# Down product: a staging ring of four pairs, sums one half ahead, and a transpose taken one and two halves later

**Profile.** The page is one execution under the profiler, slowest core; times in us unless marked ns, Lnnn a source line. Parts: engine busy times, 40 slices in busy tenths (PEclk is TensorE's granted clock), DMA queues, the critical chain, the costliest instruction groups (busy, mean ns, idle before and its releaser), DMA issues.

```text
span 2133.7 us, 28450 instructions
## 1 busy us (share of the span) xinstructions
PE 2111.3 (99%) x9793; PEld 1741.2 (82%) x9793; DVE 1650.4 (77%) x2191; ACT 1265.4 (59%) x1714; POOL 65.7 (3%) x39
## 2 busy tenths in 40 slices
PE   9999999999999999999999999999999999999999
PEld 8888888888888888777888888888888888878787
DVE  5775567788888888867767777776888888888887
ACT  6676656555655565555556677665565556556554
POOL 1111000000000000000010101000000000000000
PEclk9999999999999999999999999999999999999999
DMA  8786457666676766645576878676766676666654
GB/s 279 226 223 207 165 182 220 198 217 207 200 223 205 219 205 210 194 158 178 182 228 211 239 216 252 216 226 197 217 204 222 195 229 200 218 206 189 206 189 138
DMA packets 334442, 442.54 MB, mean 207 GB/s; under 512 B 133936, under 2 KB 136720, under 8 KB 334352
## 3 DMA queue, kind: packets, MB, share of 16 engines
q1 hardware_dynamic: 333936, 441.31, 66.2%
q0 software_dynamic: 320, 0.02, 0.0%
q10 hardware_dynamic: 96, 0.03, 0.0%
HBM read 408.27 MB, written 2.10 MB: 192 GB/s over the span
## 4 chain that ended last, share of the span: by engine, by line
PE 91%; DVE 6%; ACT 2%; issue 1%; ACTq 0%; DVEq 0%
PE work L1870 16%; PE work L1872 16%; PE work L1871 16%; PE acc L1870 13%; PE acc L1872 13%; PE acc L1871 13%; DVE w_lo L1434 3%; PE work L2036 1%; ACT w_hi L1169 1%; PE work L2074 1%; DVE xT_lo L1815 1%; DVE sums L1447 0%; PE work L1986 0%; PE work L2047 0%; DVE sums L1452 0%
## 5 line engine op out<-in xcount | busy, mean ns | idle before, releaser
L1169 ACT ACTIVATE w_hi<-raw 128x1024 fp32r<-128x1024 f32 x756 | 763.9, 1025 | 450.3 <-PE work L1872 334.6
L1434 DVE TENSOR_TENSOR w_lo<-raw,w_hi 128x1024 fp32r<-128x1024 f32 x756 | 882.8, 1179 | 130.4 <-ACT w_hi L1169 124.9
L1870 PE MATMUL work<-w_hi,xT_hi 128*128 128x512 f32 x1636 | 639.9, 391 | 17.2 <-DVE xT_lo L1815 17.2
L1872 PE MATMUL work<-w_hi,xT_lo 128*128 128x512 f32 x1636 | 638.2, 390 | 0.0
L1871 PE MATMUL work<-w_lo,xT_hi 128*128 128x512 f32 x1636 | 638.0, 390 | 0.0
L1870 PEld LDWEIGHTS work<-w_hi,xT_hi 128*128 128x128 f32 x1636 | 308.1, 188 | 87.1 <-issue 20.8
L1872 PEld LDWEIGHTS work<-w_hi,xT_lo 128*128 128x128 f32 x1636 | 307.9, 188 | 64.4
L1871 PEld LDWEIGHTS work<-w_lo,xT_hi 128*128 128x128 f32 x1636 | 308.2, 188 | 63.6
L1870 PE MATMUL acc<-w_hi,xT_hi 128*128 128x512 f32 (+1 forms) x858 | 334.0, 389 | 0.5 <-DVE w_lo L1434 0.5
L1872 PE MATMUL acc<-w_hi,xT_lo 128*128 128x512 f32 (+1 forms) x858 | 330.7, 385 | 0.0
L1871 PE MATMUL acc<-w_lo,xT_hi 128*128 128x512 f32 (+1 forms) x858 | 330.7, 385 | 0.0
(11 more groups left out here) (176 smaller groups left out, 1767.1 us busy)
## 6 DMA issues: line engine op xcount, KB each, us to landing
raw<-in_ffn_w_down_dram SPq DMA_DIRECT2D x176, 512.0 KB, 5.0
raw<-in_ffn_w_gate_dram SPq DMA_DIRECT2D x160, 512.0 KB, 3.8
raw<-in_ffn_w_up_dram SPq DMA_DIRECT2D x160, 512.0 KB, 4.7
raw<-in_odd_w_in_dram SPq DMA_DIRECT2D x48, 1024.0 KB, 5.6
raw<-in_even_w_in_dram SPq DMA_DIRECT2D x32, 1024.0 KB, 6.0
raw<-in_even_w_out_dram SPq DMA_DIRECT2D x16, 1024.0 KB, 5.1
raw<-in_odd_w_out_dram SPq DMA_DIRECT2D x16, 1024.0 KB, 6.7
bias<-in_bias_dram SPq DMA_DIRECT2D x24, 384.0 KB, 3.8
```

Source lines behind the costliest of these rows:

```text
L1169: act.activation(w_hi[:, s, 0:out], src, ACT.Copy).then_inc(hi_ready, 1)
L1434: dve.tensor_tensor(w_lo[:, s, 0:out], src, w_hi[:, s, 0:out].bitcast(F32), ALU.subtract).then_inc(lo_ready, 1)
L1870: pe.matmul(out_ps, x_hi, wh, start=start, stop=False)
L1872: return pe.matmul(out_ps, x_lo, wh, start=False, stop=stop)
```

**Timings so far.**

| what | value |
|---|---|
| time, median of 3 runs (lowest, highest) | 2135.53 us (2132.86, 2136.28) |
| the profiled execution: time, span | 2135.69 us, 2133.7 us |
| TensorE busy | 2111.3 us (99%) |
| VectorE busy | 1650.4 us (77%) |
| ScalarE busy | 1265.4 us (59%) |
| mean granted TensorE clock | 0.998 |
| DMA | 207 GB/s mean |

**Reference program.**

```python
D_MODEL, SEQ, DEPTH = 2048, 256, 2
D_FF = 5632
def swiglu(h, w_gate, w_up, w_down):
    return (jax.nn.silu(h @ w_gate) * (h @ w_up)) @ w_down
...
    for i in range(DEPTH):
        ...
        h = rmsnorm(x, ffn_norm[i])
        x = x + swiglu(h, ffn_w_gate[i], ffn_w_up[i], ffn_w_down[i])
```

**Modification.** The staging ring grows from two pairs to four (`STAGED`), so that a pair can be staged up to two pairs before its use. Its high and its low part are now written in the same half, and nothing is staged during a seven; the count `taken` of pairs used is kept apart from the count `kt` of pairs staged. The sums of weight blocks and their wait stand one half earlier. The hidden chunks that end the previous product are taken at pairs 4 and 11 of the first pass (before: in half 0 and at pair 9). In the second pass the nine mix steps are spread over halves 0 to 11. In layer 0 TensorE transposes x in halves 13 and 16; ScalarE takes the result one half later and VectorE two (before: all three in halves 10 and 12). The sevens stand at every fourth pair for the most part, with three instead of four in the second pass. Left out of the diff: the entries of the new steps and of the new argument of `mix`, `STAGED` for 2 in the slot of `stage_low`, and the same new wait `n.taken.value(1)` in the two other kinds of half.

```diff
@@ -41,10 +41,13 @@
 SEVENS = tuple((FIRST_K + i) % len(BODY) for i, of in enumerate(BODY) if of == "seven")
 DOWN_PAIRS = 22
-DOWN_SEVENS = ((7, 11, 14, 18, 21), (8, 12, 15, 18))
+DOWN_SEVENS = ((6, 10, 14, 18, 21), (10, 14, 18))
 DOWN = tuple(tuple("seven" if q in at else "last" if (p, q) == (1, DOWN_PAIRS - 1) else "eight"
                    for q in range(DOWN_PAIRS)) for p, at in enumerate(DOWN_SEVENS))
-HIDDEN_WORDS, HIDDEN_MERGE = 5, 9
+HIDDEN_MERGE, HIDDEN_WORDS, HIDDEN_LAST = 4, 7, 11
+STAGED = 4
+SECOND_MIX = (0, 1, 2, 4, 5, 6, 7, 9, 11)
+FIRST_TURN = 13
 def ends_of_use(body):
...
@@ -264,7 +268,7 @@
         xT_hi = sb("xT_hi", [P, KT, SEQ], F32R)
         xT_lo = sb("xT_lo", [P, KT, SEQ], F32R)
         x = sb("x", [P, MT, D], F32)
-        stage_hi, stage_lo = (t[:, 2 * FIRST_K:2 * FIRST_K + 4, :] for t in (xT_hi, xT_lo))
+        stage_hi, stage_lo = (t[:, 2 * FIRST_K:2 * FIRST_K + 2 * STAGED, :] for t in (xT_hi, xT_lo))
         with ExitStack() as s1:
             sums = sb("sums", [P, 4, NB], F32, s1)
             hT = sb("hT", [P, FK, SEQ], F32, s1)
...
@@ -485,6 +489,19 @@
                 n.xT.c += 1
                 n.on_pe.c += 1
+            def turn_early(step):
+                j = 0 if step < 3 else 1
+                if step in (0, 3):
+                    e.turn(j, n.x.c - 1 + j)
+                if step in (1, 4):
+                    e.turn_high(j)
+                if step in (2, 5):
+                    e.turn_low(j)
+                    n.xT.c += 1
+                    n.on_pe.c += 1
             def norm_b(t):
                 e.norm_b(t)
                 n.norm.c += 1
...
@@ -696,9 +713,9 @@
                             make_sums(i, 3, 1 if i == 0 else 0)
                         if i == 2:
                             e.hidden_words()
-                        if i == 3 and not more:
-                            stage_high(0)
-                            stage_low(0)
+                        if i >= 2 and not more:
+                            stage_high(i - 2)
+                            stage_low(i - 2)
                     seven(0)
                     eights((5, 6), PARTS["seven"][:AHEAD], middle)
...
@@ -735,8 +752,7 @@
                             closes = p == 0 and q == DOWN_PAIRS - 1
                             if closes and i == 2:
                                 e.direct_out(1, 0)
-                            ahead = dict(hi=kinds[h + AHEAD], lo=kinds[h + AHEAD - 1], staged=(n.kt.c - 1) % 2 if i == 0 else staged, begins=i == 0)
-                            staged = ahead["staged"]
+                            ahead = dict(hi=kinds[h + AHEAD], lo=kinds[h + AHEAD - 1], staged=n.taken.c % STAGED, begins=i == 0)
                             if what == "seven":
                                 half(part=i, layer=layer, first=q == sevens[0], last=q == sevens[-1], closes=closes, **ahead)
                             elif what == "last":
...
@@ -751,34 +767,39 @@
                             if what == "last" and i == 0:
                                 down_residual(2)
                             events(q, h, h - begin[sevens[-1]] - len(PARTS["seven"]))
+                            following = n.kt.c - DOWN_PAIRS * (2 * layer + p)
+                            stages = what != "seven" and following <= q + 1 + i and p * DOWN_PAIRS + following < 2 * DOWN_PAIRS
+                            if stages:
+                                stage_high(following % DOWN_PAIRS)
                             for v in sevens:
                                 to = h - begin[v]
                                 if to in (-6, -5, -4):
                                     e.down_forms(to + 6, v)
-                                if to in (-4, -3, -2):
-                                    since = begin[v] - 1 - max([begin[u] + len(PARTS["seven"]) for u in sevens if u < v], default=0)
-                                    make_sums(to + 4, since, 1 if to == -4 else 0)
+                                if to in (-5, -4, -3):
+                                    since = begin[v] - 2 - max([begin[u] + len(PARTS["seven"]) for u in sevens if u < v], default=0)
+                                    make_sums(to + 5, since, -to - 3)
                                 if to == -3:
                                     e.form_high()
                                 if to == -2:
                                     e.form_low()
                                     n.form.c += 1
-                            if i < 2 and (p, q) != (1, DOWN_PAIRS - 1):
-                                (stage_high, stage_low)[i]((q + 1) % DOWN_PAIRS)
+                            if stages:
+                                stage_low(following % DOWN_PAIRS)
+                        n.taken.c += 1
                 def first_pass(q, h, after):
                     if h < 8:
-                        tail(FB - 2, h)
+                        mix(h, turning=1)
+                    if h % 2 == 0 and q in (HIDDEN_MERGE, HIDDEN_LAST) and n.hT.c % FB:
+                        take_hidden(n.hT.c % FB)
                     if (q, h % 2) == (HIDDEN_WORDS, 0):
                         e.hidden_words()
-                    if q == HIDDEN_MERGE and n.hT.c % FB:
-                        take_hidden(FB - 1)
                 def second_pass(q, h, after):
-                    if h < 9:
-                        mix(h, (0, layer))
-                    if layer == 0 and h in (10, 12):
-                        xT(1, h // 2 - 5, n.x.c - 2 + h // 2 - 4, pair=h // 2 - 3)
+                    if h in SECOND_MIX:
+                        mix(SECOND_MIX.index(h), (0, layer))
+                    if layer == 0:
+                        turn_early(h - FIRST_TURN)
                     if 0 <= after < 4:
                         for i in ((0,), (1,), (2, 3), (4, 5))[after]:
                             e.mix_last(i)
...
@@ -1381,11 +1404,11 @@
                 if i == 2:
                     act.activation(hid[:, 1, :], work[3][:, :], ACT.Copy).then_inc(direct_free, 1)
-            def mix(i, out):
+            def mix(i, out, turning):
                 n = e.n
                 if i == 0:
-                    act.wait_ge(wordsT_loaded, n.hT.value(unit=16))
+                    act.wait_ge(wordsT_loaded, n.hT.value(turning, unit=16))
                     act.wait_ge(half_used, n.half.value(-1))
                     act.activation(shared[:, 0, :], one_g, ACT.Copy).then_inc(one_out, 1)
                 if i in (2, 4) and out is None:
...
@@ -1409,7 +1432,7 @@
             def stage_high(q):
                 n = e.n
-                s = 2 * (n.kt.c % 2)
+                s = 2 * (n.kt.c % STAGED)
                 act.wait_ge(hT_ready, n.hT.value())
                 act.wait_ge(half_used, n.half.value(-1))
                 act.activation(stage_hi[:, s:s + 2, :], hT[:, 2 * q:2 * q + 2, :], ACT.Copy).then_inc(shi_ready, 1)
...
@@ -1920,7 +1943,7 @@
                 if first_sets:
                     pe.wait_ge(acc_free[1], n.sets[1].value())
                 if staged is not None and begins:
-                    pe.wait_ge(slo_ready, n.kt.value())
+                    pe.wait_ge(slo_ready, n.taken.value(1))
                 for w in (1, 0):
                     wh, wl = (t[:, s, w * NB:(w + 1) * NB] for t in (w_hi, w_lo))
                     for m in range(MT):
```

More of the change, by code:

```diff
@@ L106, in __init__ @@
         self.form = Count()
+        self.taken = Count()
         self.x = Count()
@@ L550, in down_residual, with mix @@
                 n.x.c += 1
-            def mix(i, out=None):
-                e.mix(i, out)
+            def mix(i, out=None, turning=0):
+                e.mix(i, out, turning)
                 if out and i >= 7:
@@ L910, in __init__ @@
                          x_forms=nothing, sums=nothing, direct_out=nothing, mix=nothing, mix_last=nothing,
-                         down_forms=nothing, form_high=nothing, form_low=nothing):
+                         down_forms=nothing, form_high=nothing, form_low=nothing,
+                         turn=nothing, turn_high=nothing, turn_low=nothing):
                 self.n, self.begin, self.keep_busy, self.first_split = None, begin, keep_busy, first_split
@@ L918, in __init__ @@
                 self.gate, self.up, self.hidden, self.stage_high, self.stage_low = gate, up, hidden, stage_high, stage_low
+                self.turn, self.turn_high, self.turn_low = turn, turn_high, turn_low
                 self.mix_last, self.down_forms, self.form_high, self.form_low = mix_last, down_forms, form_high, form_low
@@ L1420, in _ @@
                       evacuate_kv=evacuate_kv, xT=xT_high, squares=squares, qkT=qkT, attend=attend,
-                      x_merge=x_merge, x_take=x_take, gate=gate, stage_high=stage_high, mix_last=mix_last, form_high=form_high, nat_merge=nat_merge, nat_scale=nat_scale)
```

(8 more changed lines are left out.)

**Outcome.** The edit saved 1.1% of the run time.

The changed kernel takes 2111.92 us (median of 4 runs, 2111.33 to 2112.63) against 2135.63 us for the kernel before (4 runs): a ratio of 0.9892, 95% interval 0.9874 to 0.9909, so 23.7 us or 1.1% faster.

A forecast was written before the change was run, and what follows sets the result against it. TensorE was taken to set the time nearly everywhere. Waits of 17.2 us plus 3.6 us for the lower clock, less 1.3 us of added matmuls and 2.5 us of remaining waits, gave 17 us off: 2118.5 us, range 2113 to 2127.

The forecast's parts named there:

- TensorE stands in the down passes for the low part of a staged pair: At the subtraction at line 1815, TensorE waits 17.2 us in 16 places for VectorE's late write; nearly all can go.
- the transposed x being taken later: Layer 0's second pass: x transposed twice and taken in the same half; the change takes it one and two halves later.
- the term of about 2.5 us of waits said to stay: Some 2.5 us of TensorE's waits stay where VectorE is full around the sevens or a pass begins.
- a whole pair more of slack for each staged pair: Each staged pair gains two halves of 12 matmuls, 5.2 us, against a longest wait of 3.6 us.
- the price of a wait: TensorE's waits on staged pairs cost 17.2 us idle plus 3.6 us for the lower clock, 20.8 us in all.
- 3.6 us for the lower clock at the transposes: Layer 0's second pass, 940 to 970 us: the lower clock costs about 3.6 us beyond 5.9 us idle.
- The cost of one seven less per layer: An ordinary pair replaces a seven in each layer: 3 matmuls more, twice, 6 x 0.217 = 1.3 us.
- The feared way to a slower time: Sums wait for a raw chunk not landed; 1.5 us at each of 16 sevens gives about 2140 us; slower 0.04.

**Why the prediction came out short.**

- The forecast said that TensorE stands in the down passes for the low part of a staged pair, which VectorE writes just before the use, that this standing is what the change takes away, and that nearly all of it could go: right. The main cause of the gain is the staging ring of four pairs, written up to two pairs ahead: put alone into the kernel before, it gave 2111.98 us, the time of the whole change (2111.92), and the changed kernel with the old staging put back took 2127.98 us with 14 waits and 11.7 us of idle time back.
- The forecast gave part of the credit to the transposed x being taken later. Alone that is worth 10.5 us (2126.16 against 2136.68 us), but it covers the same standing that the ring covers: taken out of the changed kernel, it left the time at 2111.67 us.
- The first step that failed is the term of about 2.5 us of waits said to stay around the sevens (the pairs handled by Strassen's form) and at the passes' begin. The forecast did not work this term out. None stayed: the trace of the changed kernel shows no wait of TensorE in the down passes.
- The reason that the forecast gave, a whole pair more of slack for each staged pair, holds for the two waits at the transposes of x in layer 0: 24 matmuls or 5.4 us against a longest wait of 3.6 us. Ten of the other 14 waits stood at the second pair behind a seven, which got only one half more, 12 matmuls or 2.7 us. That was enough, but the smallest reserve left is 0.8 us.
- The second step that failed is the price of a wait. The forecast counted the idle time, 17.2 us, and 3.6 us for the lower clock at the transposes. Each of the other 14 waits costs 0.25 us more than its idle time, since matmuls of 0.39 us that start every 0.227 us lose their overlap: 3.5 us that were not counted. At the two transposes clock and pipe together cost 4.8 us, not 3.6. The 3.6 came from counts, 94 instructions in 30 us against 46 in an undisturbed 10 us: 16 of the 94 are short transposes, and the 46 includes matmuls cut by the ends of the stretch (by their starts it is 44 in 10 us). Taking the two waits away alone, by the later take, brought 10.5 us for 5.9 us of idle time; that agrees with 5.9 + 4.8 = 10.7, with an interval of 6.4 to 13.5.
- Together the forecast gain was 2.5 + 3.5 + 1.2 = 7.2 us too small; less 0.8 us by which the untouched start was longer in the profiled execution, that is 6.4; the span's gain was 23.4 against the 17 forecast.
- The cost of one seven less per layer, 6 matmuls or 1.3 us, was right (at the pace of 0.227 us 1.4). With the ring alone and the sevens of before, layer 1 was 0.6 us shorter than in the changed kernel, for 3 matmuls less.
- The feared way to a slower time, sums that wait for a raw chunk wanted one half earlier, did not happen: the trace after shows no wait of VectorE for a raw chunk either.

**What to carry to other kernels.**

When an engine off the bottleneck writes an operand in the last step before its use, the bottleneck pays for every delay of that engine's queue beyond the small reserve that is left there. Here two more buffers and an earlier write removed all 16 such waits at once, whatever made them (2136.7 to 2112.0 us), while rearranging the queue without them left 14 (2128.0 us); so slack is worth trying before the queue is rearranged. Look at the reserve that is left too: it can be much smaller than the ring's depth says, 0.8 us here. Price a wait of a pipelined engine by the distance of starts across it against the pace, and add the slower matmuls behind it, not by the idle time shown. Two remedies for the same standing do not add up (the later take is worth 10.5 us alone and nothing measurable beside the ring): run each alone, and the whole without each.

**What was not expected of the hardware.**

- A busy share of TensorE of 99% went to 100% while 23.4 us of span went: busy time fell by 6.2 us though 6 matmuls were added, because matmuls in their lost overlap and at half clock count as busy. The Trainium skill, "Perfetto Trace Analysis", warns at its beginning that matmul busy time is a bad measure of how close a kernel is to roofline, since matmuls are pipelined; this trace agrees, with 2111.3 us busy before and 2105.1 after.
- The granted clock was at 0.50 of full speed in stretches behind a standing of 2.32 us and one of 3.62 us, while behind one of 1.87 us (at 800.77 us) it stayed at 1.00. Matmuls of 512 columns started 0.427 us apart at the lower clock and 0.227 at full speed, each with a weight load of its own. The Trainium skill, "TensorE: Matmul & The Clock Gate", Part 1, gives 426.7 and 215.7 ns for back-to-back matmuls of 512 columns; the first agrees, the second is 5% less than the pace of this kernel, and the trace decides.
